# Last stage of a hybrid decoder trunk: a tile's final factor and store behind the next tile's first piece

**Profiler page.** The page is one execution under the profiler, slowest core; times in us unless marked ns, Lnnn a source line. Parts: engine busy times, 40 slices in busy tenths (PEclk is TensorE's granted clock), DMA queues, the critical chain, the costliest instruction groups (busy, mean ns, idle before and its releaser), DMA issues.

```text
span 449.0 us, 7759 instructions; the slowest of 8 cores (445.5 to 449.0 us)
## 1 busy us (share of the span) xinstructions
PE 425.6 (95%) x2335; PEld 196.2 (44%) x2335; DVE 298.3 (66%) x639; ACT 177.1 (39%) x298; POOL 154.6 (34%) x248
## 2 busy tenths in 40 slices
PE   2888999999999999999999999999999999999991
PEld 1433445444444444444444444444444444444440
DVE  2767456676985677966487767667566655867644
ACT  3433253374123824348142751137312651324144
POOL 8364011710035453741047272181004210480043
PEclk9998999999999999999999999999999999999996
DMA  7999999990608814730547005010050004320013
GB/s 195 172 172 181 223 248 208 169 166 11 99 7 157 164 34 117 222 111 1 77 124 271 3 9 96 1 30 5 17 79 0 2 0 92 126 90 3 1 54 133
DMA packets 36120, 43.43 MB, mean 97 GB/s; under 512 B 27448, under 2 KB 28112, under 8 KB 34512
## 3 DMA queue, kind: packets, MB, share of 16 engines
q0 software_dynamic: 4288, 20.45, 23.7%
q1 hardware_dynamic: 5296, 14.88, 10.5%
q10 hardware_dynamic: 26496, 7.62, 9.4%
HBM read 42.19 MB, written 10.09 MB: 116 GB/s over the span
## 4 chain that ended last, share of the span: by engine, by line
PE 87%; DMA 6%; ACT 2%; DVE 2%; POOL 1%; issue 1%; ACTq 0%; DVEq 0%; POOLq 0%
PE pF L546 59%; PE pF L1087 22%; DMA win<-win_h 6%; PE pF L1054 2%; PE pF L1016 2%; ACT vscr L828 1%; PE pT L576 1%; DVE xg L1096 1%; POOL win L323 1%; PE pF L576 1%; PE pF L1045 1%; ACT hT L876 0%; POOL xg L310 0%; PE pT L513 0%; ACT ssx L851 0%
## 5 line engine op out<-in xcount | busy, mean ns | idle before, releaser
L546 PE MATMUL pF<-hT,win 128*128 128x512 bf16 x1024 | 233.0, 381 | 3.3 <-DMA win<-win_h 2.5
L546 PEld LDWEIGHTS pF<-hT,win 128*128 128x128 bf16 x1024 | 99.0, 98 | 120.6 <-issue 8.3
L1087 PE MATMUL pF<-wout,mix 128*128 128x512 bf16 (+1 forms) x520 | 112.3, 376 | 0.1
L1087 PEld LDWEIGHTS pF<-wout,mix 128*128 128x128 bf16 x520 | 50.5, 98 | 59.6 <-issue 1.2
L1096 DVE TENSOR_TENSOR xg<-pF,xg 128x512 f32<-128x512 f32 (+1 forms) x65 | 43.2, 679 | 28.1 <-PE pF L1087 27.9
L454 POOL TENSOR_SCALAR ssx<-ssx 128x1 f32<-128x1 f32 (+3 forms) x24 | 12.6, 526 | 134.1 <-ACT vscr L491 126.1
L546 PE MATMUL pF<-win,hT 128*128 128x512 bf16 x256 | 56.9, 379 | 0.1
L491 ACT ACTIVATE vscr<-xg 128x1024 bf16<-128x1024 f32 x40 | 42.2, 1056 | 30.1 <-DVE xg L1096 22.1
L503 ACT ACTIVATE hb<-xg,ssx 128x1024 bf16<-128x1024 f32 x28 | 30.7, 1141 | 58.6 <-PE pF L1087 26.5
L632 ACT ACTIVATE vscr<-pF 128x512 f32<-128x512 f32 x32 | 19.1, 597 | 71.1 <-PE pF L546 58.5
L454 POOL TENSOR_SCALAR ss<-ss 128x4 f32<-128x4 f32 (+1 forms) x34 | 9.5, 281 | 96.9 <-DVE ss L635 96.3
(11 more groups left out here) (111 smaller groups left out, 338.7 us busy)
## 6 DMA issues: line engine op xcount, KB each, us to landing
win<-win_h POOLq DMA_DIRECT2D x8, 1024.0 KB, 45.5
y<-xg SPq DMA_DIRECT2D x12, 512.0 KB, 3.3
xg<-x SPq DMA_DIRECT2D x9, 512.0 KB, 5.5
wout<-wout_h POOLq DMA_DIRECT2D x4, 1024.0 KB, 32.3
xg<-x POOLq DMA_DIRECT2D x7, 512.0 KB, 45.7
win<-win_h POOLq DMA_DIRECT2D x4, 256.0 KB, 13.1
win<-win_h POOLq DMA_DIRECT2D x2, 512.0 KB, 20.1
y<-hT SPq DMA_DIRECT2D x4, 256.0 KB, 2.0
```

Of the source, the lines that this page charges most:

```text
L546: r = h.matmul(out=out_ap, lhsT=lhsT(k), rhs=rhs(k), start=(k == 0), stop=(k == 7))
L1087: r = h.matmul(out=pf[:, 0:w], lhsT=mix[:, k, i * 128:(i + 1) * 128], rhs=wout[l][:, hf, k, c0:c0 + w], start=(k == 0), stop=(k == 7))
```

**Starting point.**

| what | us |
|---|---|
| median of 3 runs (lowest to highest) | 450.76 (450.23 to 451.02) |
| the profiled execution: its own time, its span | 450.75, 449.0 |
| spans of the 8 cores | 445.5 to 449.0 |
| PE, DVE, ACT, POOL busy in the span | 425.6, 298.3, 177.1, 154.6 |
| last item: starts of the four tiles' first squares on ACT | 427.97, 432.83, 437.32, 441.80 |
| ACT's last store issue: start, length | 446.15, 0.34 |
| the last item's stores, issue to landing (median): SP, ACT | 2.0, 2.6 |

**Reference program.**

```python
def rmsnorm(x, g):
    xf = x.astype(jnp.float32)
    y = xf * lax.rsqrt(jnp.mean(xf * xf, axis=-1, keepdims=True) + EPS)
    return (y * g.astype(jnp.float32)).astype(x.dtype)

def layer(x, ...):
    ...
    y = x + jnp.einsum('bte,ed->btd', jnp.concatenate([a_out, b_out], axis=-1), w_out)
    return y, new_pool, new_v

# D_MODEL = 1024, SEQ = 2048, DEPTH = 2, EPS = 1e-6
y_prompt = rmsnorm(yp, final_norm_g)
```

**Change tried.** Tile i's reciprocal, its two factors and its two stores are emitted behind the first piece of tile i + 1 (add, square, mean, product with the gain); the last tile's stay behind its own root. The first piece's mean (sum plus EPS) goes from VectorE to GpSimd for the first three tiles and is emitted ahead of the product with the gain; the last tile's joined mean comes behind the add of its third piece. The last tile's products with the gain are all on VectorE and go to `yd`, the storage of `d_sb` (the pooled rows, read for the last time before this stage), instead of the half of `yt` that tile 1 used. The factor and the store are the same operations as before.

```diff
@@ -260,6 +260,7 @@
         yt = hT[:, :, :].rearrange("p k t -> p (k t)").bitcast(F32).rearrange("p (a d) -> p a d", a=2)
+        yd = d_sb[:, :, :].rearrange("p g t -> p (g t)").bitcast(F32)
...
-                S.emit(DVE, lambda h: h.tensor_scalar(out=rsx[:, a:a + 1], in0=ssx[:, a:a + 1], scalar1=EPS,
-                                                      scalar2=None, op0=ALU.add),
+                S.emit(POOL, lambda h: h.tensor_scalar(out=rsx[:, a:a + 1], in0=ssx[:, a:a + 1], scalar1=EPS,
+                                                       scalar2=None, op0=ALU.add),
                        reads=[buf(f"ssx_{a}")], writes=[buf(f"rsx_{a}")])
 
-            def rstd_parts(self, i, last):
+            def root(self, i, last):
                 c, c1 = self.cols(i)[last], self.cols(i)[last - 1]
-                self.cr = c
+                self.cr[i] = c
                 S.emit(ACT, lambda h: h.activation(out=rsx[:, c:c + 1], in_=ssx[:, c:c + 1], func=AF.Sqrt,
                                                    bias=rsx[:, c1:c1 + 1]),
                        reads=[buf(f"ssx_{c}"), buf(f"rsx_{c1}")], writes=[buf(f"rsx_{c}")])
+
+            def yrow(self, i, c):
+
+                if i == TPG - 1:
+                    return yd[:, c], [buf(f"d{j}") for j in self.quarters(c)]
+                return yt[:, i % 2, c], [buf(f"yt{i % 2}{j}") for j in self.quarters(c)]
+
+            def recip(self, i):
+                c = self.cr[i]
                 S.emit(DVE, lambda h: h.reciprocal(out=rsx[:, c:c + 1], in_=rsx[:, c:c + 1]),
                        reads=[buf(f"rsx_{c}")], writes=[buf(f"rsx_{c}")])
 
             def times_g(self, i, c):
                 xa = xap(self.G, i)[:, c]
-                S.emit(POOL if c.stop - c.start == 512 else DVE, lambda h: h.tensor_tensor(out=yt[:, i % 2, c], in0=xa, in1=g_bc[:, c], op=ALU.mult),
-                       reads=[xbuf(self.G, i, c), buf("g_bc2")], writes=[buf(f"yt{i % 2}{j}") for j in self.quarters(c)])
+                ya, yb = self.yrow(i, c)
+                S.emit(POOL if i < TPG - 1 else DVE, lambda h: h.tensor_tensor(out=ya, in0=xa, in1=g_bc[:, c], op=ALU.mult),
+                       reads=[xbuf(self.G, i, c), buf("g_bc2")], writes=yb)
...
-            def store_parts(self, i, pieces):
-                c = self.cr
+            def store_parts(self, i):
+                c = self.cr[i]
...
                     for p, c in enumerate(pieces):
                         out_cols(i, c)
+                        if p == 2:
+                            fin.mean_part(i, p - 1)
                         fin.square_part(i, p, c)
+                        if p == 0 and i < TPG - 1:
+                            fin.mean_part(i, p)
                         fin.times_g(i, c)
-                        if p + 2 == len(pieces):
-                            fin.mean_part(i, p)
-                    fin.rstd_parts(i, len(pieces) - 1)
-                    fin.store_parts(i, pieces)
+                        if p == 0 and i:
+                            fin.recip(i - 1)
+                            fin.store_parts(i - 1)
+                    fin.root(i, len(pieces) - 1)
+                    if i == TPG - 1:
+                        fin.recip(i)
+                        fin.store_parts(i)
                     continue
```

More of the change, by code:

```diff
@@ L807, in __init__ @@
                 self.c2 = self.c1 + TPG
+                self.cr = {}
                 ctr["c"] += TPG + 1
@@ L858, in times_g @@
                 xa = xap(self.G, i)[:, c]
-                S.emit(POOL if c.stop - c.start == 512 else DVE, lambda h: h.tensor_tensor(out=yt[:, i % 2, c], in0=xa, in1=g_bc[:, c], op=ALU.mult),
-                       reads=[xbuf(self.G, i, c), buf("g_bc2")], writes=[buf(f"yt{i % 2}{j}") for j in self.quarters(c)])
+                ya, yb = self.yrow(i, c)
+                S.emit(POOL if i < TPG - 1 else DVE, lambda h: h.tensor_tensor(out=ya, in0=xa, in1=g_bc[:, c], op=ALU.mult),
+                       reads=[xbuf(self.G, i, c), buf("g_bc2")], writes=yb)
             def quarters(self, c):
                 return range(c.start // 256, c.stop // 256)
-            def store_parts(self, i, pieces):
-                c = self.cr
+            def store_parts(self, i):
+                c = self.cr[i]
                 t = self.G * TPG + i
                 for n, s in enumerate((slice(0, 512), slice(512, 1024))):
-                    yb = [buf(f"yt{i % 2}{j}") for j in self.quarters(s)]
+                    ya, yb = self.yrow(i, s)
                     rd = yb + [buf(f"rsx_{c}")]
                     if n:
-                        S.emit(DVE, lambda h, s=s: h.tensor_scalar(out=yt[:, i % 2, s], in0=yt[:, i % 2, s],
-                                                                   scalar1=rsx[:, c:c + 1], scalar2=None, op0=ALU.mult),
+                        S.emit(DVE, lambda h, ya=ya: h.tensor_scalar(out=ya, in0=ya, scalar1=rsx[:, c:c + 1], scalar2=None,
+                                                                     op0=ALU.mult), reads=rd, writes=yb)
+                    else:
+                        S.emit(ACT, lambda h, ya=ya: h.activation(out=ya, in_=ya, func=AF.Copy, scale=rsx[:, c:c + 1]),
                                reads=rd, writes=yb)
[L875 to L878, removed]
+                    S.emit((ACT, SP)[n], lambda h, s=s, ya=ya: h.dma_start(out=y_d[t * 128:t * 128 + 128, s], in_=ya),
                            reads=yb, dma=_okey())
```

**Outcome.** Run time went down by 0.58%.

| what | before | changed |
|---|---|---|
| median us | 450.23 (11 runs) | 447.77 (11 runs) |
| ratio to before, 95% interval | 1 | 0.9942 (0.9931 to 0.9953) |
| span of the profiled execution, slowest core | 449.0 | 445.5 |

The kernel became 0.58% faster, about 2.6 us (450.23 x 0.0058; 2.1 to 3.1 by the interval). The medians are over all runs, but two of the 11 changed ones (483.62 and 531.80 us) fell in a slower state, in which the cores of one die show a lower granted clock, and the ratio leaves those two out.

The account below looks back on a forecast made before the run. The prediction took the tiles' ring through ScalarE and VectorE, not TensorE, as the limit at the end. Moving the last add from 443.95 to near 441.4 with the tail unchanged summed to about -2.5 us: 448.3 us, within 447.3 to 449.6.

Parts of the forecast that it names:

- TensorE is not the limit at the end: Kernel end before: TensorE's last matmul ends at 439.19 us, VectorE's last add to the stream is done only at 443.95.
- a ring through ScalarE: Last four tiles: square, root, reciprocal, factor, store issue, then next add on VectorE; 4.48 us a tile against TensorE's 3.5.
- The last add ends near 441.4: Last tile, VectorE: the last add was to end near 441.4 us instead of 443.95, the adds following TensorE.
- the sum: VectorE's last tile: first product's end at 439.4 us, then reciprocal, factor, adds and product; last add near 441.4.
- The terms alone (0.16, 0.49, 0.4, 0.4, 0.41): VectorE behind the last tile's first product: reciprocal 0.16, factor 0.49, an add and a product some 0.4 each, last add 0.41.
- the stated 0.1: Last tile on VectorE: about 0.1 us between the operations from the first product to the last add.
- The tail behind the last add stays: Behind the last add: square, root, reciprocal, factor, issue and landing were to stay as before.
- The other side: Mean on GpSimd delays products, VectorE's factor waits ahead of the next add: 2.5 us lost, 0.5 more, 451.3; slower 0.03.

**Why the prediction was right.**

The forecast was 448.3 us (447.3 to 449.6), 2.5 us below before; the kernel took 447.77, 0.9942 of before (0.9931 to 0.9953), about 2.6 us less. The forecast counts from 450.76, the median of the first three runs; over 11 runs before is 450.23, so the drop is what can be compared.

The main cause: on VectorE every tile's reciprocal and factor stood ahead of the next tile's first add, and the reciprocal waited 1.36 us for ScalarE's root. With reciprocal, factor and store behind the next tile's first piece this wait is gone from the adds: the third and the last tile's first adds now wait 1.03 us for TensorE, and the tiles come 3.45 us apart instead of 4.48. From the end of TensorE's last matmul to the end of ScalarE's last store issue, called the distance here, it takes 4.36 us instead of 7.30.

- *TensorE is not the limit at the end.* Right. Before, VectorE finished the last add 4.76 us behind TensorE's last matmul; after, 1.77.
- *Square, root, reciprocal, factor and store issue form a ring through ScalarE that gives each tile 4.48 us, and the order breaks it.* Right, and it is the main cause. With the order alone, tiles came 3.45 us apart, and the distance fell from 7.3 us to 5.0 to 5.2 on five of eight cores: 2.1 to 2.3 of the 2.94 us that the whole change gives. With only the last tile's part in the old order it fell to 7.1, and the time was 0.9991 of before (0.9978 to 1.0005). One link is named too many: the store issue was not in the ring, as ScalarE was done with the third tile's at 441.70 us in the kernel before (441.36 + 0.34), 0.10 ahead of the next square, and that square waited for VectorE's add.
- *The last add ends near 441.4, 2.2 us behind TensorE's last matmul.* Mis-sized by 0.44 us: it came 1.77 behind. The prediction let GpSimd work on the third tile until 0.2 us behind TensorE's end and stretched VectorE's first product of the last tile up to there. GpSimd was done 0.64 us before TensorE's end (435.46 + 2.50 = 437.96 against 438.60), and the product took 0.75 us, little more than the 0.69 that it took beside an idle GpSimd, so it ended 0.10 before TensorE's end: 0.31 of the 0.44. For what follows the sum has 2.0 us and the trace 1.87. The terms alone (0.16, 0.49, 0.4, 0.4, 0.41) give 1.86; with the stated 0.1 in each of the four gaps they would give 2.26 and an end at 441.7, so 441.4 leaves only 0.14 for all gaps together. As the last add came earlier than summed, the distance shrank by 2.94 us and not by 2.5; the time, 2.1 to 3.1 us less, can't tell these two apart, so that 2.5 and 2.6 lie so close is in part luck.
- *The tail behind the last add stays.* Right: from the end of the last add to the end of ScalarE's last issue it was 2.54 us before and is 2.59 after.
- *The other side: the mean on GpSimd delays the products, VectorE's factor waits for them, and the ring closes again.* The wait came, the closing didn't: on the slowest core the first two tiles' factors wait 0.31 and 0.42 us for GpSimd's product, but the next tiles' first adds still wait 1.03 us for TensorE. With the means on VectorE the distance was longer, not shorter, 4.70 to 4.77 us on half of the cores and 5.5 on the other half, against 4.36.
- *What the prediction did not see:* the order alone does not give the whole gain safely. It took 0.9968 of before (0.9954 to 0.9982). On three of eight cores of its profiled execution the second tile's factor on VectorE took 1.6 us instead of 0.49, the distance there was 6.16 us, and the slowest core is the metric. GpSimd's product of the next tile but one goes into the storage that a store still reads; it starts 0.19 us behind that store's landing, and where this falls 0.02 to 0.05 us behind the start of the factor, the factor waits.
- *What the other two parts do.* Each keeps such a meeting out. With the mean on GpSimd ahead of the product, the product comes behind the factor (mean at 435.17 us, when the factor of 434.69 us was over, product at 435.46); with the last tile's rows in storage that no store reads, and its first product on VectorE, the third tile's factor meets none. With only that storage and that product put back as they were before, the third tile's factor took 1.57 to 1.59 us on five cores and the distance there was 5.0 us, but 4.36 as in the changed kernel on the other three. So where nothing meets, that storage and that product give nothing beside the rest of the change. In the changed kernel all 32 factors of the eight cores took 0.48 to 0.49 us. That the meeting hangs on the store's landing was shown by giving the third tile's rows storage of their own, with the means on VectorE: no factor over 0.56 us, and 4.48 to 4.50 us of distance on all cores, where the means on VectorE without this gave 4.70 to 5.54.

Open: what share of the time the mean's place alone is worth (0.9953 with it undone beside 0.9942, with overlapping intervals), the late mean of the last tile, which was not tried by itself, and why a factor that by the recorded starts is first by up to 0.05 us loses.

**What to carry to other kernels.**

Where an engine works in order, put what closes one tile (reciprocal, factor, store) behind the next tile's first work. Look at the pitch of the tiles beside the pitch of TensorE to see whether that is the limit. When an instruction of one engine is let go by a landing store, compare all cores: one of equal code may lose a microsecond where another does not, and the slowest sets the time. Storage that no store reads, or an instruction ahead that puts the start off, kept the two apart here.

**What the runs showed of the hardware.**

A VectorE factor of 128x512 f32 that starts 0.02 to 0.05 us ahead of GpSimd's product of the same size took 1.57 to 1.60 us instead of 0.49 and ended 0.28 us behind the product (16 cases in four profiled executions). When it started 0.05 to 0.33 us ahead it took 0.49, and GpSimd's product was the one that grew (15 cases; 1.52 us instead of 1.26 at 0.09, 1.29 at 0.33). At a recorded 0.05 both occurred. So a few hundredths of a microsecond decide which engine pays, and VectorE pays 1.1 us where GpSimd pays up to 0.3.

A product that waited for a store started 0.19 us behind the store's landing on every core of these four executions, also where the trace names another releaser.

From the start of its issue on ScalarE to its landing the first tile's store of 128x512 f32 took 2.51 to 2.67 us on the eight cores of one execution, and that spread was enough to make cores with the same code differ by 0.9 to 1.2 us.
